# The third gathered group of a differential head goes behind tile 3, and the norm's root ahead of the second exponentials

## The edit

On VectorE the mix of tile 3 comes ahead of the maxima of the next head's tile 0. On ScalarE the exponentials of the next head's tile 0 move from the start of tile 3 to behind its evacuations, and the root of the norm moves ahead of the exponentials of tile 1. On both engines a head's third group moves from behind tile 2 to behind tile 3 (on ScalarE its gelu goes ahead of the evacuation of tile 3). TensorE's and GpSimd's lists stay as they are.

```diff
+HEAD_HOOKS = (0, 1, 3)
...
                     for tile in range(NT):
-                        if tile + 1 < NT or not last:
-                            exps((tile + 1) % NT, (F, F))
                         if tile == 0 and not first:
                             norm_root_of_head()
-                        if tile < 3:
-                            hook.front(*hook.of_head(turn, j, tile), 1)
+                        if tile + 1 < NT:
+                            exps(tile + 1, (F, F))
+                        if tile in HEAD_HOOKS:
+                            hook.front(*hook.of_head(turn, j, HEAD_HOOKS.index(tile)), 1)
...
                         if tile == 3:
                             empty(VB, qkv[1 - j][2])
-                        if tile < 3:
-                            hook.back(*hook.of_head(turn, j, tile), 1)
+                            if not last:
+                                exps(0, (F, F))
+                        if tile in HEAD_HOOKS:
+                            hook.back(*hook.of_head(turn, j, HEAD_HOOKS.index(tile)), 1)
...
                         if tile + 1 < NT:
                             unit_max(tile + 1, j)
-                        elif not last:
+                        if tile == NT - 2:
+
+                            dve.memset(spare(pad), 0.0).then_inc(z_read[j], 1)
+                        unit_mix(tile)
+                        if tile == NT - 1 and not last:
                             dve.wait_ge(z_in[1 - j], turn * 16 + s * Z_PER_SEQ)
                             unit_max(0, 1 - j)
-                        if tile == NT - 2:
-
-                            dve.memset(spare(pad), 0.0).then_inc(z_read[j], 1)
-                        unit_mix(tile)
                         if tile == 0 and not first:
                             head_out(h - 1)
-                        if tile < NT - 1:
-                            hook.front(*hook.of_head(turn, j, tile), 1)
-                        if tile < NT - 1:
-                            hook.back(*hook.of_head(turn, j, tile), 1)
+                        if tile in HEAD_HOOKS:
+                            hook.front(*hook.of_head(turn, j, HEAD_HOOKS.index(tile)), 1)
+                        if tile in HEAD_HOOKS:
+                            hook.back(*hook.of_head(turn, j, HEAD_HOOKS.index(tile)), 1)
```

More of the change, by code:

```diff
@@ L1625, in head @@
                             unit_max(tile + 1, j)
-                        elif not last:
-                            dve.wait_ge(z_in[1 - j], turn * 16 + s * Z_PER_SEQ)
-                            unit_max(0, 1 - j)
                         if tile == NT - 2:
@@ L1632, in head @@
                         unit_mix(tile)
+                        if tile == NT - 1 and not last:
+                            dve.wait_ge(z_in[1 - j], turn * 16 + s * Z_PER_SEQ)
+                            unit_max(0, 1 - j)
                         if tile == 0 and not first:
                             head_out(h - 1)
-                        if tile < NT - 1:
-                            hook.front(*hook.of_head(turn, j, tile), 1)
-                        if tile < NT - 1:
-                            hook.back(*hook.of_head(turn, j, tile), 1)
+                        if tile in HEAD_HOOKS:
+                            hook.front(*hook.of_head(turn, j, HEAD_HOOKS.index(tile)), 1)
+                        if tile in HEAD_HOOKS:
+                            hook.back(*hook.of_head(turn, j, HEAD_HOOKS.index(tile)), 1)
                     used[PA].up(2)
```

## The program it belongs to

```python
s1 = jnp.einsum('bqhd,bkhd->bhqk', qblk[:, :, :, 0], k1, preferred_element_type=jnp.float32) * scale + bias
s2 = jnp.einsum('bqhd,bkhd->bhqk', qblk[:, :, :, 1], k2, preferred_element_type=jnp.float32) * scale + bias
attn = jax.nn.softmax(s1, axis=-1) - lam * jax.nn.softmax(s2, axis=-1)
return jnp.einsum('bhqk,bkhe->bqhe', attn.astype(v.dtype), v, preferred_element_type=jnp.float32)
...
oa = rms_norm(oa, g_subln) * (1.0 - lam_init)
```

```python
u = jnp.take(expert_u, experts, axis=0)
vv = jnp.take(expert_v, experts, axis=0)
a = jax.nn.gelu(jnp.einsum('td,thkd->thk', xc, u, preferred_element_type=jnp.float32), approximate=False) * g
return jnp.einsum('thk,thkd->td', a.astype(vv.dtype), vv, preferred_element_type=jnp.float32)
```

## The kernel as it stood

| what | value |
|---|---|
| time, median of 3 | 4782.82 us |
| the profiled execution's own time | 4783.26 us |
| its span in the profile | 4780.9 us |
| busy PE / DVE / ACT / POOL | 3665.1 / 2715.8 / 1062.7 / 2663.8 us |
| DMA | 1267.39 MB, mean 265 GB/s |

### One profiled run, no edit

The page is one execution under the profiler, slowest core; times in us unless marked ns, Lnnn a source line. Parts: engine busy times, 40 slices in busy tenths (PEclk is TensorE's granted clock), DMA queues, the critical chain, the costliest instruction groups (busy, mean ns, idle before and its releaser), DMA issues.

```text
span 4780.9 us, 38571 instructions
## 1 busy us (share of the span) xinstructions
PE 3665.1 (77%) x9534; PEld 1696.3 (35%) x9534; DVE 2715.8 (57%) x6338; ACT 1062.7 (22%) x2403; POOL 2663.8 (56%) x2853
## 2 busy tenths in 40 slices
PE   8999997986887767787773796458876776766767
PEld 2444554433443333344332342223322222322222
DVE  2343113005888588888888777698854344344443
ACT  1333332001212234333322010011211111111111
POOL 0000000001887665677888666468787777777776
PEclk9999998998998988888786798679987888888888
DMA  7121221224999787799999798679999999999998
GB/s 261 57 64 46 66 62 33 77 73 155 355 348 330 282 293 271 259 327 346 348 355 327 286 345 327 249 284 343 329 344 330 336 346 347 335 334 345 344 337 312
DMA packets 475435, 1267.39 MB, mean 265 GB/s; under 512 B 56664, under 2 KB 186104, under 8 KB 472992
## 3 DMA queue, kind: packets, MB, share of 16 engines
q0 software_dynamic: 297888, 1084.10, 62.2%
q1 hardware_dynamic: 175680, 176.51, 11.8%
q10 hardware_dynamic: 1728, 5.24, 0.3%
HBM read 1250.85 MB, written 14.84 MB: 265 GB/s over the span
## 4 chain that ended last, share of the span: by engine, by line
POOL 31%; PE 23%; issue 22%; DVE 18%; DMA 3%; ACT 2%; POOLq 1%; SPq 0%; DVEq 0%; ACTq 0%
POOL vrows L698 16%; POOL urows L686 11%; PE bank_pv L779 6%; PE bank_pa L779 5%; DVE vsum L1481 5%; DVE urows L1440 4%; PE bank_xa L779 3%; POOL pad_p L665 2%; PE bank_xv L779 2%; POOL experts_now L679 1%; DMA vrows<-in_expert_v,experts_now 1%; DVE region L1647 1%; PE bank_o L801 1%; DMA urows<-in_expert_u,experts_now 1%; PE bank_xv L801 1%
## 5 line engine op out<-in xcount | busy, mean ns | idle before, releaser
L1440 DVE CUSTOM_DVE_ANT_0 urows<-urows,h_tile 128x1024 f32<-128x1024 f32 x1024 | 1235.6, 1225 | 803.9 <-DMA urows<-in_expert_u,experts_now 769.5
L698 POOL DMA_INDIRECT vrows<-in_expert_v,experts_now x1024 | 1196.1, 1168 | 273.2 <-issue 237.9
L686 POOL DMA_INDIRECT urows<-in_expert_u,experts_now x1024 | 1110.1, 1084 | 305.2 <-issue 303.4
L779 PE MATMUL bank_pa<-hT,w 128*128 128x512 f32 x1792 | 823.3, 614 | 48.8 <-DVE region L1586 15.1
L801 PE MATMUL bank_s<-vrows,vdiag 128*128 128x512 f32 x1024 | 559.9, 709 | 225.4 <-DMA vrows<-in_expert_v,experts_now 203.3
L714 POOL DMA_DIRECT2D h_tile<-h_tiles x2 | 1.3, 652 | 1129.3 <-DMA h_tiles<-region 1129.3
L801 PE MATMUL bank_o<-vrows,vdiag 128*128 128x512 f32 x768 | 451.2, 672 | 198.8 <-DMA vrows<-in_expert_v,experts_now 155.2
L1155 ACT ACTIVATE vdiag<-ident,weights 128x128 f32<-128x128 f32 x640 | 214.3, 392 | 1392.5 <-DVE weights L1458 1214.8
L779 PEld LDWEIGHTS bank_pa<-hT,w 128*128 128x128 f32 x1792 | 346.7, 197 | 493.9 <-issue 457.0
L1481 DVE SCALAR_TENSOR_TENSOR vsum<-vrows,weights,vsum 128x1024 f32<-128x1024 f32 x384 | 494.1, 1287 | 38.5 <-DMA vrows<-in_expert_v,experts_now 28.4
L665 POOL TENSOR_TENSOR pad_p<-zeros 1x1 f32<-1x1 f32 x512 | 235.8, 461 | 342.7 <-DVE dots L1440 278.0
(11 more groups left out here) (265 smaller groups left out, 3867.6 us busy)
## 6 DMA issues: line engine op xcount, KB each, us to landing
w<-in_w_heads SPq DMA_DIRECT2D x120, 512.0 KB, 6.4
w<-in_w_merge SPq DMA_DIRECT2D x48, 512.0 KB, 3.7
w<-in_w_query SPq DMA_DIRECT2D x32, 576.0 KB, 7.1
urows<-in_expert_u,experts_now POOLq DMA_INDIRECT x1024, 6.1
vrows<-in_expert_v,experts_now POOLq DMA_INDIRECT x1024, 6.3
urows<-in_w_ada SPq DMA_DIRECT2D x8, 1536.0 KB, 6.5
vrows<-in_w_ada SPq DMA_DIRECT2D x8, 1536.0 KB, 7.5
w<-in_w_out SPq DMA_DIRECT2D x16, 512.0 KB, 6.2
```

The lines of the kernel that those rows point to most:

```text
L686: pool.indirect_dma_start(out=urows[:, h * GS + k, :], out_offset=None, in_=ins["expert_u"], in_offset=bass.IndirectOffsetOnAxis(ap=now[:, ...
L698: pool.indirect_dma_start(out=vrows[:, h * GS + k, :], out_offset=None, in_=ins["expert_v"], in_offset=bass.IndirectOffsetOnAxis(ap=now[:, ...
L779: mm = pe.matmul(out, lhsT(c), rhs(c), start=(c == 0), stop=(c == n - 1))
L1440: dve.tensor_tensor_reduce(urows[:, j, :], urows[:, j, :], h2_tile[:, b, :], 1.0, 0.0, ALU.mult, ALU.add, dots[:, p, k:k + 1]).then_inc(u_ ...
```

## Expected

VectorE was taken to bound the second sequence's attention and TensorE the first sequence. From 4782.8 us, 42 us and 5 us were taken off, giving 4736 us, with 4716 to 4756 us in 8 of 10 cases.

## Timing with the edit

The edit saved 1.4% of the run time.

The changed kernel takes 4717.7 us (median of 4 runs, 4715.02 to 4719.35), the kernel before 4785.56 us beside it; the ratio is 0.9861, with a 95% interval of 0.9846 to 0.9875. By the ratio that is about 67 us less (0.0139 of 4785.56). The profiled execution has a span of 4717.0 us, against 4780.9 us before.

What follows compares the result with a forecast made beforehand.

Steps and rivals of the forecast that it cites:

- the hole: Head boundary, second sequence: 8.96 us from tile 3's mix to the norm reciprocal, VectorE idle for 5.98 us of them.
- that term: Second sequence's heads: the third group's roughly 10 us of VectorE work fills the boundary idle time, saving 5.3 us eight times, 42 us.
- The new waits on VectorE: Second sequence: waits for tile 3's exponentials and the next head's first scores, together 0.4 to 1 us a head.
- the term that was mis-sized: First sequence, TensorE the limit: wait for tile 3's mix goes, some 1.9 us at the square replaces it; 5 us saved.
- the old clock of 0.77 at the boundary: First sequence, around the head boundary: TensorE's granted clock, already 0.77 before the change, was expected to gain little.
- The other side: Denser gathers and weight loads saturate DMA, 42 us return as row waits, first sequence loses 1 to 2 us a head: 4795 us.

## Looking back

### Why the prediction was right in direction, and too small in one term

**What bounds the heads of the second sequence, and the hole.** The prediction had VectorE as the limit, with a stretch of about 6 us a head in which it waits for the transposes, the scores, the value products, the exponentials and the root of the norm. The measurements bear this out. This is the main cause of the result: the third group's VectorE work of about 10 us, which needs nothing of that chain, now runs while the chain does. Between the first and the last norm of the second sequence VectorE's busy time stayed at 313 us and its idle time fell from 57.0 to 15.4 us. With that group alone put back behind tile 2 the idle time was 55.6 us and the kernel took 4773.29 us, against 4717.7 us changed and about 4786 us before. A full head of the second sequence fell from 52.8 to 54.0 us to 47.1 to 48.9 us, of which VectorE works 45.3 to 45.5 us. The group's move with all the rest in the old order was not run, so how much of this it gives without the new order is not shown.

**The size of that term.** 42 us were forecast (5.3 us for each of eight heads), and 46.0 us measured from the first projection to the last norm: 4.1 us up to the first norm, 5.7 us a head in the mean for the next six, and 7.7 us for the last. The new waits on VectorE, put at 0.4 to 1 us a head, measured 4.6 us for scores over the stage and fractions of a microsecond for the rest.

**The root.** Moving it was told as a part of the change and given no price of its own. It has one: with the root alone back behind the second exponentials the kernel took 4736.69 us, since VectorE then waits 2.0 us a head for it. Without the group's move the new places of root, mix, maxima and exponentials are worth nothing in this sequence (369.9 us from the first norm to the last against 370.4 us).

**The first sequence was the term that was mis-sized.** The prediction had TensorE as the limit and its wait of 2.18 us for the mix of tile 3 gone, both right. It then took it that a wait of 1.9 us at the norm's square replaces this one and that the clock gains little, and allowed 0.7 us a head, 5 us in all. Measured: the six full heads went from 36.9 to 34.2 us in the mean, 2.7 us less. 1.2 us of it is idle time: the 2.18 us for the mix and 0.69 us for the square became a single wait of 1.68 us. The other 1.5 us is the clock: before, five of the six heads had a granted clock of 0.95 (busy time 34.1 to 34.3 us) and one of 1.00 (32.6 us), and now all six have 1.00 (32.4 to 32.5 us). The step that failed was to carry the old clock of 0.77 at the boundary over to a boundary whose waits had changed. Over the seven stretches between the eight norms it came to 14.8 us: 16.2 us from the six heads, less 1.4 us by which the last stretch grew (30.7 to 32.2 us). With the root alone put back the last stretch is 30.7 us again. With the old order in the first sequence alone the kernel took 4741.24 us, with the maxima alone ahead of the mix again, in both sequences, 4756.43 us, and there the seven stretches of the first took 20.3 us more than in the changed kernel.

Not all of this reached the second sequence. In the profiled execution the scores and the first projection right behind the differential heads ran slower (2.02 us instead of 1.31, and 9.78 us for 16 matmuls instead of 7.13): about 3.4 us given back. That belongs to this execution and not to the order: in the runs with only the group or only the root put back they took 1.31 and 7.13 us. With 2.2 us gained up to the first norm, the second sequence began 13.7 us earlier.

The Trainium skill, page "TensorE: Matmul & The Clock Gate", section "What's actually happening", says that the hardware judges TensorE's recent activity in windows that run free of the kernel, so that a change of clock depends on where in them the work falls. The trace of the run with the maxima alone ahead of the mix agrees: behind a wait of 2.18 us the four score matmuls took 1.13 us in one head, and behind a wait of 2.19 us 2.08 us in the next. The windows themselves are not seen in it.

**The other side.** The strongest way to a slower kernel was that denser gathers fill the DMA engines and the gain returns as waits for rows. The traffic rose nearly as forecast (310), to 299 to 308 GB/s a head with a DMA share of 0.86 to 0.90 (from 268 to 285 GB/s and 0.77 to 0.83). VectorE's list of waits names no gathered rows. What did show is one engine over: TensorE waited for weight slabs six times, 13.3 us in all and up to 4.3 us, where before it was once for 1.0 us. VectorE's waits name none of it.

**The sum.** The forecast was 4736 us with a range of 4716 to 4756; measured 4717.7 us, at its lower edge. In the spans, 13.7 us were gained up to the second sequence (5 forecast), 46.0 us in its heads (42 forecast), and 4.2 us behind them (none forecast). The last figure has no shown cause: this stretch took 2712 to 2725 us in the six profiled executions, in no order that follows the changes. It could as well have gone the other way.

### What to carry to other kernels

Where the limiting engine waits at a boundary for a chain that runs over the other engines, look for a block of its own work that needs nothing of that chain, and put it there. Count then every link that must be done when the block ends: here the root, behind one set of exponentials, would still have cost 2 us a head. Reordering the chain without such a block may only move the wait, as with the group put back behind tile 2, where VectorE's idle time between the norms was 55.6 us against 57.0 us before.

Where TensorE is the limit, price a wait twice: its idle time, and the granted clock of the matmuls behind it, read from the rows of several like stretches and not assumed to stay.

### What the runs showed of the hardware that was not expected

The same wait of TensorE had different prices. With the maxima alone put back ahead of the mix, of two neighbouring heads with waits of 2.18 and 2.19 us one kept a granted clock of 1.00 and took 36.60 us, the other had 0.96 and took 38.00 us. Over three profiled executions with that wait (the kernel before, the old order in the first sequence alone, the maxima alone put back) 14 of 18 full heads of the first sequence had a clock of 0.95 to 0.96, and 4 had 1.00. In the three without it, where one wait of 1.68 us is left, all 18 had 1.00. So a single head does not tell what the wait costs.

A switch of function on ScalarE cost 1.29 us from the start of the table load to the start of the next activation (1853.15 to 1854.44 us), and nothing where the load could run during a wait (the load at 1859.38 us, with its activation waiting for VectorE's maxima until 1862.84 us). The Trainium skill, page "ScalarE: Activation LUTs", section "What ACT_TABLE_LOAD costs", gives about 1283 ns for the load, which this trace confirms. It adds about 1380 ns of drain to each switch; here the activation starts 1.29 us after the load does, so no such part shows, and the measured price is 1.29 us.
